# Moving the low part of one weight tile from VectorE to GpSimd, in two halves

### Which function is being tuned?

```python
def first_block(x, ...):                                  # ends with
    x = x + g_f * moe_expert_choice(h2, router_w[l], expert_w_gate[l], expert_w_up[l], expert_w_down[l])
    return rmsnorm(x, final_norm_w)

def second_block(x, ...):                                 # starts with
    h = rms_norm(x, norm_mix_g[i])
    proj = jnp.einsum('bsd,dc->bsc', h, w_in[i])
    (q, k, v, z_a, gk_low, cb, cc, xc, z_c, g_a, g_c) = jnp.split(proj, idx, axis=-1)
```

### Which lines change?

VectorE no longer subtracts the first tile's low part. GpSimd does it at the end of its program in two halves of 1024 columns, the first behind the first half of ScalarE's rounding and the second behind the second. TensorE's low pass over this tile waits for the first half ahead of k = 0 and for the second ahead of k = 4, where it waited for the whole.

```diff
--- before.py
+++ after.py
@@ -1416,7 +1416,6 @@
                     e.tensor_copy(YE[:, 512:1024], B[4]).then_inc(*v_moe("y", x))
             add_up(NE - 1)
             y_lo(7)
-            lo(SECOND)
 
 
             lo(SECOND + 1)
@@ -1753,6 +1752,11 @@
             e.wait_ge(*p_exp.at("tile", last_tile(zone_at(1))))
             e.memset(PT2, 0.0).then_inc(*g_misc("PT2"))
 
+            for i, hi_half in enumerate((a_hi.at("first half"), a_hi.at(SECOND))):
+                c = slice(1024 * i, 1024 * i + 1024)
+                e.wait_ge(*hi_half)
+                e.tensor_tensor(lo_(SECOND)[:, c], raw(SECOND)[:, c], hi_(SECOND)[:, c].bitcast(F32), ALU.subtract).then_inc(*g_misc("lo", i))
+
 
         def tensor(e):
             left = {}
@@ -2483,8 +2487,9 @@
                     e.matmul(ps[:, 256 * j:256 * j + 256], wh[:, k, half(j)], yh(k), start=k == 0 and j == 0, stop=False)
                     e.matmul(ps[:, 256 * j:256 * j + 256], wh[:, k, half(j)], yl(k), start=False, stop=False)
                 low_gate((k,))
-            e.wait_ge(*v_lo.at(n))
             for k in range(8):
+                if k % 4 == 0:
+                    e.wait_ge(*g_misc.at("lo", k // 4))
                 for j in range(2):
                     mm = e.matmul(ps[:, 256 * j:256 * j + 256], wl[:, k, half(j)], yh(k), start=False, stop=k == 7 and j == 1)
             mm.then_inc(*p_proj("q2", 0))
```

### What did one profiled run look like?

The page is one execution under the profiler, slowest core; times in us unless marked ns, Lnnn a source line. Parts: engine busy times, 40 slices in busy tenths (PEclk is TensorE's granted clock), DMA queues, the critical chain, the costliest instruction groups (busy, mean ns, idle before and its releaser), DMA issues.

```text
span 1521.2 us, 18938 instructions
## 1 busy us (share of the span) xinstructions
PE 1190.4 (78%) x8246; PEld 746.1 (49%) x8246; DVE 560.1 (37%) x824; ACT 424.6 (28%) x556; POOL 35.7 (2%) x50
## 2 busy tenths in 40 slices
PE   6999999998665665665666656656666899999998
PEld 3878899943221121221212212212212689999997
DVE  4898776501110110100101101101101597777566
ACT  3766555232000000000000000000000454467545
POOL 0011000000000000000000000000000000000000
PEclk9999999999786888778778778878877999999999
DMA  9747769899999999999999999999999845456551
GB/s 348 253 155 250 276 257 351 318 402 428 432 430 431 434 429 433 433 431 433 432 432 432 430 433 433 429 433 433 429 433 427 311 154 176 151 188 194 185 180 53
DMA packets 110525, 520.60 MB, mean 342 GB/s; under 512 B 6128, under 2 KB 86000, under 8 KB 93696
## 3 DMA queue, kind: packets, MB, share of 16 engines
q1 hardware_dynamic: 110320, 519.63, 85.0%
q10 hardware_dynamic: 144, 0.09, 0.0%
HBM read 518.66 MB, written 1.05 MB: 342 GB/s over the span
## 4 chain that ended last, share of the span: by engine, by line
DMA 48%; PE 47%; SPq 2%; DVE 2%; ACT 1%; issue 0%; DVEq 0%
PE B L1799 24%; DMA four<-in_wu 15%; DMA four<-in_wd 15%; DMA four<-in_wg 15%; PE B L2373 5%; DMA wslot<-in_w_in 2%; PE B L2401 2%; PE B L1982 2%; PE B L2288 2%; PE B L1807 2%; PE B L1970 1%; PE B L1778 1%; PE B L1985 1%; PE B L1811 1%; SPq L434 1%; PE B L2243 1%
## 5 line engine op out<-in xcount | busy, mean ns | idle before, releaser
L2373 PE MATMUL B<-four,tk 128*32 128x512 f32 x1792 | 288.0, 801 | 194.8 <-DMA four<-in_wu 132.5
L2373 PEld LDWEIGHTS B<-four,tk 128*32 128x32 f32 x1792 | 68.9, 141 | 396.2 <-issue 245.9
L2401 PE MATMUL B<-four,hidT 128*32 128x512 f32 x896 | 151.2, 832 | 94.9 <-DMA four<-in_wd 93.2
L1799 PE MATMUL B<-hnh,whj 128*128 128x256 f32 x488 | 138.3, 283 | 0.0
L1799 PE MATMUL B<-hnh,wslot_r 128*128 128x256 f32 x488 | 137.7, 282 | 0.0
L1799 PE MATMUL B<-hn_r,whj 128*128 128x256 f32 x488 | 137.3, 281 | 0.0
L2401 PEld LDWEIGHTS B<-four,hidT 128*32 128x32 f32 x896 | 36.0, 145 | 199.6 <-issue 107.5
L1026 DVE TENSOR_TENSOR wslot_r<-wslot,whj 128x2048 fp32r<-128x2048 f32 x52 | 118.8, 2289 | 31.1 <-ACT whj L552 31.0
L552 ACT ACTIVATE whj<-wslot 128x2048 fp32r<-128x2048 f32 x51 | 97.3, 1913 | 87.6 <-PE B L1799 82.0
L1385 DVE SCALAR_TENSOR_TENSOR x<-B,mod,x 128x256 f32<-128x256 f32 x128 | 55.9, 479 | 153.4 <-PE B L2363 148.1
L1416 DVE COPY ye<-B 128x512 f32<-128x512 f32 x15 | 10.4, 691 | 272.3 <-PE B L2401 258.3
(11 more groups left out here) (543 smaller groups left out, 2090.3 us busy)
## 6 DMA issues: line engine op xcount, KB each, us to landing
four<-in_wu SPq DMA_DIRECT2D x29, 4096.0 KB, 33.4
four<-in_wd SPq DMA_DIRECT2D x28, 4096.0 KB, 33.7
four<-in_wg SPq DMA_DIRECT2D x28, 4096.0 KB, 33.2
wslot<-in_w_in SPq DMA_DIRECT2D x58, 1024.0 KB, 5.2
aslot<-in_ada_w SPq DMA_DIRECT2D x16, 1024.0 KB, 6.8
pair<-in_wg SPq DMA_DIRECT2D x7, 2048.0 KB, 12.3
pair<-in_wd SPq DMA_DIRECT2D x4, 2048.0 KB, 25.7
pair<-in_wu SPq DMA_DIRECT2D x3, 2048.0 KB, 12.1
```

Source lines behind the costliest of these rows:

```text
L1799: mm = e.matmul(ps, l, r, start=k == 0 and j == 0, stop=k == kn - 1 and j == 2)
L2373: mm = e.matmul(B[m][32 * j:32 * j + 32, :], TK[x % 2][:, k, :], columns(t, j), start=k == 0, stop=k == 7)
L2401: mm = e.matmul(B[3 + db][32 * c:32 * c + 32, :], hidT[:, 128 * c + 32 * j:128 * c + 32 * j + 32], v2(tile_at_page(t + c // 2))[:, c % 2, ...
```

### What were the times without the change?

| | |
|---|---|
| median of 3 runs | 1524.13 us (1523.78 to 1524.41) |
| profiled execution | 1523.25 us, span 1521.2 us, granted TensorE clock 0.89 |
| busy TensorE / weight load | 1190.4 us (78%) / 746.1 us (49%) |
| busy VectorE | 560.1 us (37%) |
| busy ScalarE | 424.6 us (28%) |
| busy GpSimd | 35.7 us (2%) |
| chain that ended last | DMA 48%, TensorE 47%, the queue of SyncE 2%, VectorE 2%, ScalarE 1% |

### Did it help?

New time over old: 1.002, so close to no change.

The changed kernel takes 1527.31 us (median; 1525.82 to 1528.29), the kernel before, measured with it again, 1524.17 us (1522.72 to 1525.12): 3.14 us more, a ratio of 1.002 with an interval of 1.0013 to 1.0028. The profiled execution took 1525.82 us, its span 1523.9 us. GpSimd's busy time rises from 35.7 to 43.8 us and TensorE's from 1190.4 to 1193.8. VectorE's stays, 560.1 to 560.7, although a subtraction of 2.2 us has left it: the trace books an instruction that is held up as busy, so a busy total doesn't show a hold.

The account below looks back on a forecast made before the run. The prediction took a chain of waits through VectorE and ScalarE to bound the kernel around the change; GpSimd's holds make the third tile about 3 us late, nearly all reaching the end: 1524.1 + 2.8 = 1526.9 us, range 1523.2 to 1528.6.

Parts of the forecast that it names:

- Moving the subtraction relieves VectorE by about 0.9 us: Before the second weight tile: its low-part subtraction, waiting for its rounding, ends near 1205.9 instead of 1206.8, gain about 0.9 us.
- The forecast's sum: Kernel time before plus the delay reaching the end: 1524.1 + 2.8 = 1526.9 us.
- its alternative: Low parts of y not held: both GpSimd halves done before TensorE asks, the 0.9 us gain stays, time 1523.2 us.
- A VectorE instruction that reads two SBUF operands stands still while GpSimd subtracts: At the low parts of y: held during GpSimd's subtractions, as an earlier VectorE subtraction took 1.41 us instead of 0.68.
- Two holds, about 3 us together: First low part of y waits until about 1198.1, next until about 1200.5; later pieces come some 3 us late.
- The second tile about 2.2 us late: TensorE's start of the second weight tile: about 2.2 us late, because ScalarE rounds that tile after the last piece.
- Nearly all of it reaches the end: From the third tile, about 3 us late, TensorE runs without gaps to the tail, so nearly all the delay remains.

### Why the forecast held

The forecast was a small loss, 1524.1 to 1526.9 us, since GpSimd's subtractions would hold up VectorE on the path. The kernel went from 1524.17 to 1527.31 us. The main cause is that hold: each of GpSimd's two halves stops one VectorE instruction with two SBUF operands, the low part of a piece of y, which takes 2.18 us in place of 0.48. That is 3.40 us on a chain in which VectorE and ScalarE take turns with only 0.1 us to spare (3.40 less 3.30), and the first matrix product of the third weight tile, behind which TensorE waits only 0.6 us more in either kernel, starts 3.30 us late. Of the chances, 0.50 went to a change within 0.2% and 0.45 to a slower kernel; the measured 0.2%, with an interval of 0.13 to 0.28%, lies on the border between them and decides for neither.

- *Moving the subtraction relieves VectorE by about 0.9 us.* This was right as far as the second weight tile, and wrong at the end of the path. With the subtraction taken out of both VectorE and GpSimd the second tile started 0.8 us earlier and the kernel took 1524.14 us against 1524.04: nothing gained. The low part of the third tile ends that stretch, behind ScalarE's squares, which VectorE's relief does not move; VectorE then waited 0.67 us for them. The forecast's sum went by the third tile and did not subtract the 0.9, so this step cost it nothing; it would have been wrong in its alternative, a time of 1523.2 us if the low parts of y weren't held.
- *A VectorE instruction that reads two SBUF operands stands still while GpSimd subtracts.* Right, and shown by two runs. With two GpSimd subtractions added to the kernel before, whose result nothing on the path needs, the kernel took 1526.45 us against 1524.04. With GpSimd busy for 3.6 us at clearing a buffer, which reads nothing, it took 1523.97 us, and the low parts of y lay inside the clearing at 0.48 us. VectorE's additions to x, which take one operand from PSUM and one from SBUF, kept their 0.47 us. The Trainium skill has this rule: "SBUF — State Buffer", section "Who interferes with whom", says that a VectorE instruction with two SBUF inputs contends with a GpSimd instruction that reads SBUF and not with one that only writes it. The section "Summary: rules for kernel authors" of the same page of the Trainium skill adds that of two such instructions the second to issue is blocked until the first finishes. The traces agree in all three points: 2.18 us beside the reading subtraction, 0.48 beside the clearing, and, with GpSimd's halves issued 0.45 and 0.64 us ahead of the low parts that they held, ends 0.28 us after GpSimd's.
- *Two holds, about 3 us together.* Right in kind, a little short. The halves were taken as 2.1 us each, twice a 512-column instruction of 1.08; the first took 2.35, and the second 2.22 from the moment VectorE gave way. The two holds added 3.40 us, and the third tile came 3.30 late in place of 3. That is the term that was mis-sized: 2.8 us forecast, 3.14 measured.
- *The second tile about 2.2 us late.* Mis-sized without effect: it was 3.34 late. TensorE idled for 0.84 and 1.35 us ahead of the first two delayed pieces, and its granted clock then fell from 1.00 to 0.50, from the 2.4 to the 1.2 GHz level, for about 3 us; so its low pass over the first tile, and not VectorE, set the start of the second tile. With the clock kept at 1.00 by small products in those gaps the second tile started 0.8 us earlier, TensorE waited 0.74 us for VectorE's low part of the third, and the kernel took 1527.52 us. The clock's fall was paid for out of slack, and that was luck: the forecast had no such term, and with the fall TensorE's own chain brought the third tile no more than 0.1 us later than without it.
- *Nearly all of it reaches the end.* Right: 3.30 us at the third tile, 3.14 in the time of the kernel. With the two unneeded subtractions added to the kernel before, whose holds are shorter (1.83 and 1.72 us), it was 2.48 at the third tile and 2.41 in the time.

### What carries over to other kernels?

An idle GpSimd is not free help for VectorE: while it reads SBUF, a VectorE instruction with two SBUF operands waits for the end of GpSimd's whole instruction, so look at what VectorE does in just those microseconds before moving work there. Place GpSimd's reading instructions where VectorE waits, or where it takes one operand from PSUM, as its additions to x do, which kept their 0.47 us; here 4.9 us of GpSimd work turned a 0.48 us instruction on a tight chain into 2.18 us, twice. And before counting on a relief, follow the chain past the next wait: one engine's 0.9 us were worth nothing, since another engine's work ended the stretch.

### What did the runs show of the hardware that was not expected?

- TensorE's granted clock fell to half after idle times of only 0.84 and 1.35 us with one piece's seven products between them, while in the kernel before with two GpSimd subtractions added whose result nothing needs, with idle times of 0.49 and 0.89 us at the same places, it stayed at 1.00.
- The hold is one GpSimd instruction long, not the whole run of them: VectorE's waiting instruction went in between GpSimd's two halves (it ended at 1197.98, the second half, issued at 1197.66, at 1200.20). It had itself been issued first, at 1195.80; whether anything but the order of issue decides is not shown.
- GpSimd's subtraction of 128 x 1024 took 1.89 to 1.95 us where both operands were the same buffer and the result plain float, and 2.35 us with two buffers and a rounded type as the result. Which of the two differences makes it was not tried.
